# Sample attention with 32 rows and columns for each branch and pair of key/value heads

## The edit

Scores and attend are computed for each branch and pair of key/value groups by itself. In the score, each product has the 32 query columns of its pair in place of 64, and writes 32 rows of the result in place of 64 rows that the second pair adds to. In the attend, each product has the 32 columns of probabilities of its branch and pair and the 128 columns of values of its pair; before, it had 64 and 256. The result's rows then have 2 groups of 64 columns in place of 4, and VectorE's weighted sum over the groups goes over 2.

```diff
-    c[:, C_GRP:C_GRP + KVH] = (r[:, None] // 16) % KVH == np.arange(KVH)[None]
+    c[:, C_GRP:C_GRP + 2] = (r[:, None] // 16) % 2 == np.arange(2)[None]
...
+def sample_rows(y, u):
+
+    return slice(y * 64 + u * 32, y * 64 + u * 32 + 32)
...
     for h in range(2):
-        for u in range(2):
-            for y in range(2):
-                pe.matmul(ps[y * 64:y * 64 + 64, h, 0:HALF], s.qst[:, u, :], s.kT[:, y, u, h * HALF:(h + 1) * HALF],
-                          start=(u == 0), stop=False)
+        for y in range(2):
+            for u in range(2):
+                pe.matmul(ps[sample_rows(y, u), h, 0:HALF], s.qst[:, u, u * 32:u * 32 + 32],
+                          s.kT[:, y, u, h * HALF:(h + 1) * HALF], start=True, stop=False)
...
-    both = (slice(0, 64), slice(64, P))
     for n in range(NPAGE):
         for y in range(2):
-            pe.matmul(ps[both[y], 0, 0:KVW], s.pT[:, n, both[y]], s.vn[:, y, n, :], start=(n == 0), stop=False)
+            for u in range(2):
+                pe.matmul(ps[sample_rows(y, u), 0, 0:P], s.pT[:, n, sample_rows(y, u)],
+                          s.vn[:, y, n, u * P:(u + 1) * P], start=(n == 0), stop=False)
     for y in range(2):
-        pe.matmul(ps[both[y], 0, 0:KVW], s.pT[0:SAMP, 4, both[y]],
-                  s.at.qkv[0:SAMP, 4, (VS, VW)[y]:(VS, VW)[y] + KVW], start=False, stop=True)
+        for u in range(2):
+            col = (VS, VW)[y] + u * P
+            pe.matmul(ps[sample_rows(y, u), 0, 0:P], s.pT[0:SAMP, 4, sample_rows(y, u)],
+                      s.at.qkv[0:SAMP, 4, col:col + P], start=False, stop=True)
...
-    dve.tensor_tensor(s.tmp, ps[:, 0, 0:KVW].rearrange("p (g d) -> p g d", g=KVH),
-                      s.mcoef[:, :].unsqueeze(2).broadcast_to([P, KVH, DH]), ALU.mult).then_inc(s.res_step, 1)
+    dve.tensor_tensor(s.tmp, ps[:, 0, 0:P].rearrange("p (g d) -> p g d", g=2),
+                      s.mcoef[:, :].unsqueeze(2).broadcast_to([P, 2, DH]), ALU.mult).then_inc(s.res_step, 1)
```

More of the change, by code:

```diff
@@ L59 @@
 C_GRP = C_COLM + DB * SAMP
-C_SUM = C_GRP + KVH
+C_SUM = C_GRP + 2
 C_KB = C_SUM + P
@@ L1452, in __init__ @@
         self.pcT = whi[:, 2400:2464]
-        self.tmp = whi[:, 2464:2720].rearrange("p (g d) -> p g d", g=KVH)
+        self.tmp = whi[:, 2464:2592].rearrange("p (g d) -> p g d", g=2)
         self.vn = wlo[:, 704:2752].rearrange("p (y n c) -> p y n c", y=2, n=NPAGE)
@@ L1458, in __init__ @@
         self.mx2, self.mx = sb("s_max2", [P, 2]), sb("s_mx", [P, 2])
-        self.sums, self.coef, self.mcoef = sb("s_sums", [P, 2]), sb("s_coef", [P, 2]), sb("s_group_coef", [P, KVH])
+        self.sums, self.coef, self.mcoef = sb("s_sums", [P, 2]), sb("s_coef", [P, 2]), sb("s_group_coef", [P, 2])
         names = ("s_page_in", "s_vc_turned", "s_vc_moved", "s_filled", "s_k_landed", "s_v_landed", "s_k_turned",
@@ L1671, in sample_vector_probs @@
     dve.wait_ge(s.coefs, 4 * b + 3)
-    dve.tensor_scalar(s.mcoef[:, :], core.const[:, C_GRP:C_GRP + KVH], s.coef[:, 0:1], None, ALU.mult
+    dve.tensor_scalar(s.mcoef[:, :], core.const[:, C_GRP:C_GRP + 2], s.coef[:, 0:1], None, ALU.mult
                       ).then_inc(s.coefs, 1)
```

## What the kernel has to compute

```python
def _attend(q, k, v, mask):
    s = jnp.einsum('...tgrd,...sgd->...tgrs', q, k).astype(jnp.float32) * HEAD_DIM ** -0.5
    p = _masked_softmax(s, mask[..., :, None, None, :])
    return jnp.einsum('...tgrs,...sgd->...tgrd', p.astype(v.dtype), v)
...
o = gates[..., 0:1] * o_c + gates[..., 1:2] * o_s + gates[..., 2:3] * o_w
```

## Baseline

| | before |
|---|---|
| median time, us | 1754.53 |
| span of the profiled execution, us | 1750.5 |
| TensorE busy (PE), us | 1584.0 (90%) |
| TensorE weight loads (PEld), us | 1274.7 (73%) |
| VectorE busy, us | 782.7 (45%) |
| ScalarE busy, us | 621.7 (36%) |
| GpSimd busy, us | 599.0 (34%) |

### Its profile

The page is one execution under the profiler, slowest core; times in us unless marked ns, Lnnn a source line. Parts: engine busy times, 40 slices in busy tenths (PEclk is TensorE's granted clock), DMA queues, the critical chain, the costliest instruction groups (busy, mean ns, idle before and its releaser), DMA issues. The chain is left out here.

```text
span 1750.5 us, 33723 instructions
## 1 busy us (share of the span) xinstructions
PE 1584.0 (90%) x13100; PEld 1274.7 (73%) x13100; DVE 782.7 (45%) x1341; ACT 621.7 (36%) x1111; POOL 599.0 (34%) x458
## 2 busy tenths in 40 slices
PE   5989967988879889999999988999967999999997
PEld 4668855656657667888888876877755788888886
DVE  2643145455555346644442244354355554443323
ACT  4433222323323344333332144435435433333222
POOL 3023200101110325655553325323142665555330
PEclk9999976989989898999999998999989999999999
DMA  9623046211112421333343222333221133334311
GB/s 214 158 73 95 27 130 236 76 49 49 48 48 73 121 61 37 109 96 95 96 128 100 77 59 60 118 102 118 94 66 56 58 99 96 96 100 118 98 39 52
DMA packets 227444, 158.62 MB, mean 91 GB/s; under 512 B 12810, under 2 KB 221354, under 8 KB 227010
## 3 DMA queue, kind: packets, MB, share of 16 engines
q1 hardware_dynamic: 225484, 151.48, 29.4%
q0 software_dynamic: 1856, 5.70, 1.5%
HBM read 146.46 MB, written 19.02 MB: 95 GB/s over the span
## 5 line engine op out<-in xcount | busy, mean ns | idle before, releaser
L282 POOL TENSOR_TENSOR wlo<-wst,whi 128x1024 bf16<-128x1024 f32 (+1 forms) x180 | 417.3, 2322 | 517.9 <-ACT whi L271 517.9
L298 PE MATMUL ps<-hhi,whi 128*128 128x272 f16 x1760 | 493.0, 280 | 21.4 <-PEq L184 21.4
L299 PE MATMUL ps<-hlo,whi 128*128 128x272 bf16 x1760 | 493.0, 280 | 0.0
L300 PE MATMUL ps<-hhi,wlo 128*128 128x272 f16 x1760 | 493.0, 280 | 0.0
L271 ACT CAST whi<-wst 128x1024 f16<-128x1024 f32 (+1 forms) x180 | 197.3, 1103 | 190.0 <-PE ps L300 179.4
L298 PEld LDWEIGHTS ps<-hhi,whi 128*128 128x128 f16 x1760 | 172.8, 98 | 56.0 <-issue 22.7
L299 PEld LDWEIGHTS ps<-hlo,whi 128*128 128x128 f16 x1760 | 172.7, 98 | 34.3
L298 PE MATMUL ps<-g_hi,whi 128*128 128x272 f16 x704 | 196.5, 279 | 0.0
L299 PE MATMUL ps<-g_lo,whi 128*128 128x272 bf16 x704 | 196.5, 279 | 0.0
L300 PE MATMUL ps<-g_hi,wlo 128*128 128x272 f16 x704 | 196.5, 279 | 0.0
L300 PEld LDWEIGHTS ps<-hhi,wlo 128*128 128x128 bf16 x1760 | 172.8, 98 | 32.5
(11 more groups left out here) (410 smaller groups left out, 2604.5 us busy)
## 6 DMA issues: line engine op xcount, KB each, us to landing
wst<-in_ffn_w_up SPq DMA_DIRECT2D x88, 512.0 KB, 3.7
wst<-in_ffn_w_down SPq DMA_DIRECT2D x32, 704.0 KB, 4.7
wst<-in_gla_w_in SPq DMA_DIRECT2D x24, 512.0 KB, 3.7
wst<-in_nsa_w_in SPq DMA_DIRECT2D x20, 512.0 KB, 3.5
out_win_s<-in_state_win_kv SPq DMA_DIRECT2D x8, 1016.0 KB, 17.0
chunks<-in_cache_nsa_kv SPq DMA_DIRECT2D x16, 256.0 KB, 25.9
chunks<-in_cache_nsa_kv POOLq DMA_DIRECT2D x16, 256.0 KB, 21.5
wst<-in_cache_nsa_kv SPq DMA_DIRECT2D x32, 128.0 KB, 2.2
```

Of the source, the lines that this page charges most:

```text
L282: pool.tensor_tensor(core.wlo[:, k, 0:w], core.wst[:, k, 0:w], core.whi[:, k, 0:w], ALU.subtract).then_inc(core.w_lo, 1)
L298: pe.matmul(out, a_hi, b_hi, start=start and j == 0, stop=False)
L299: pe.matmul(out, a_hi, b_lo, start=False, stop=False)
L300: last = pe.matmul(out, a_lo, b_hi, start=False, stop=stop and j == n - 1)
```

## Expected

TensorE was taken to bound the prompt-attention loop; score 0.8, attend 0.7 and new rows 0.25 us made 1.75 us per sample, 14 for eight. Nine tenths kept, 12.5 us, gave 1742 us, range 1736 to 1749.

## On the chip

New time over old: 0.9902, so faster.

After the change the kernel takes 1737.68 us, the median of 4 runs (1737.08 to 1740.5), against 1754.59 us (1754.51 to 1755.96): 16.9 us less, ratio 0.9902 with a 95% interval of 0.989 to 0.9915, that is 14.9 to 19.3 us. The profiled execution was the longest of these four, at 1740.5 us, so the spans of the two profiles differ by less (11.7 us) than the medians do.

The account below looks back on a forecast made before the run.

Parts of the forecast that it names:

- TensorE bounds the loop: Prompt-attention loop: TensorE is busy 15.10 of 16 us, so score and attend time on it is paid nearly in full.
- Float32 on 32 columns overlaps like the 16-bit products of the projection: Score and attend: four groups of 32 work together as in the projection's quarters, about 0.028 us per instruction.
- 0.8 us for the score: Each sample's score: the spacing of its 16 starts halves, 15 x 0.055 = 0.8 us saved.
- 0.7 for the attend: Each sample's attend: twice the instructions, half the columns, 31 x 0.028 + 0.3 = 1.15 us in place of 1.87.
- 0.25 for the new rows: Each sample's new rows, 4 instructions taking 0.65 us before: about 0.25 us saved.
- The tenth that was taken off for new waits: Prompt-attention loop: some of TensorE's gain becomes waits for row maxima; nine tenths of 14 us kept, 12.5 us.
- VectorE counted for nothing: VectorE's product and sum shrink to 128 elements, but it then idles 3.05 us until the prompt's attend ends: no gain.
- The prediction's way to 1770 us: Rival: fp32 instructions keep 0.11 us spacing; score stays, attend's 20 added cost 16 us, 1770 us; slower side 0.04.
- Its milder form: Rival: only the attend is held by its weight loads; 7 us of gain left, 1747 us; no chance of its own.

## Afterwards

### Why the prediction was right, and where its terms were off

**The main cause.** The kernel got faster because four groups of 32 columns of TensorE now work at once on a sample's score and attend, where two groups of 64 did, in a loop in which TensorE is the busy engine. One sample's score fell from 1.98 to 1.06 us, its attend from 1.87 to 1.01 and its new rows from 0.58 to 0.35: 16.1 us for eight samples, and 16.9 us were measured (1754.59 to 1737.68 us). Two readings show that it is the overlap and not that a narrower product is cheaper. In the trace, the score's instructions started two at a time, some 0.23 us from pair to pair, and now start four at a time, again some 0.23 us from four to four; that is also what one such instruction takes on all 128 columns of TensorE (1.83 us for eight). And with the same products sorted so that the four of one column group follow each other, the attend took 2.39 us and the kernel 1750.02 us. That order hardly moved the score (1.08 us), so for the score the first reading carries the cause.

**TensorE bounds the loop.** The prediction read this from 15.10 busy us in a stretch of 16. It held: after the change the answering stretch shows 15.05, and over seven samples TensorE's busy time fell by 13.4 us while the stretch became 12.9 us shorter. In a round of one sample at a granted clock of 1.00 in both kernels, all of the 2.0 us arrive (28.55 to 26.52 us).

**Float32 on 32 columns overlaps like the 16-bit products of the projection.** The prediction took this from products that stream 256 columns and start four to every 0.11 us (0.12 in the two rows it read, 0.11 in those that follow in the trace). The overlap held: 32 instructions in 1.01 us are 0.032 us each, against the 0.028 that was counted. But these stream 128 columns, so for each column they take about twice as long as the 16-bit ones. The prediction gave no reason why the spacing of 256 columns should hold for 128, and that the two came out so close is in part luck. The attend before would have given a reason: 1.87 / 16 = 0.117 us for each instruction, and with half the columns on twice the groups a quarter of it, 0.029. The Trainium skill, "TensorEngine Tiling (Array Packing)", section "Key Properties", says that different tiles of the array can load weights and multiply in parallel. The trace agrees: four instructions of the attend on four groups take 0.126 us, and one such instruction on all 128 columns 0.12. The Trainium skill, "TensorEngine Tiling (Array Packing)", section "When to Use Tiling", gives 2× column tiling for 64 columns and 4× for 32; an estimate from these figures is a factor of 2 between the two. The score's own factor in the traces is 1.98 / 1.06 = 1.87.

**The sizes were a little low.** The prediction had 0.8 us for the score, 0.7 for the attend and 0.25 for the new rows, 1.75 in all; the trace has 0.92, 0.86 and 0.23, together 2.01. The score's term counted 15 spacings between 16 starts and took the last instruction's end from its modelled length; the next work's start, 392.00 in the trace of before, gives the full 1.98 us that could be halved. For the attend it kept 0.3 us for the drain at the end (its terms add up to 1.17 us, which it wrote as 1.15), and 1.01 us is all that there is, drain included.

**The tenth that was taken off for new waits was hardly lost to waits.** The prediction let some of the gain turn into waits for row maxima. TensorE's wait of 0.84 us for one is still 0.84 us after, and its idle time over seven samples went from 35.2 to 35.7 us. From the first turning of a sample's keys to the first product of the projection behind the attention, which holds all eight samples, the profiles have 293.6 us (299.0 to 592.6) before and 278.9 (303.6 to 582.5) after: 14.7 of the 16.1 us. Of the missing 1.4, some 1.1 lie in the one round that ran at a lower granted clock than before (0.82 against 0.90), and some 0.2 in the last sample, behind which TensorE waits 1.77 us for VectorE in place of 1.11. So nine tenths of the gain did arrive in this pair of profiles, but mostly for another reason than the one that was forecast. Terms 0.26 us too small for each sample (2.1 us in all) and the tenth (some 1.4) bring the 12.5 us that were forecast to 16.0. The 0.9 us from there to the measured 16.9 lie within its interval of 14.9 to 19.3 us and are not explained.

**VectorE counted for nothing.** The prediction gave the smaller product and sum on VectorE no value, because VectorE idles behind them until the prompt's attend ends. With the sum stretched to 256 elements again, 3.5 us more on VectorE, the kernel took 1737.57 us against 1737.68: no difference. It held for seven of the eight samples; at the last one TensorE does wait for VectorE, 2.21 us with the long sum and 1.77 with the short one, so there the saving is worth 0.44 us.

**The slower side.** The prediction's way to 1770 us was that an instruction keeps its spacing of 0.11 us whatever its width. The spacing fell to 0.032 us in the attend, so it did not arise. (Its own terms, 20 instructions of 0.11 us for eight samples, give 17.6 us where it wrote 16.) Its milder form, in which the attend alone is held by its weight loads, falls with the run in which the attend alone was changed, which gave 9.0 us.

### What to carry to other kernels

Where products need only 32 of TensorE's columns and TensorE bounds the stretch, give each its own group of 32 and interleave the groups: here this nearly halved the time of products that were half zeros or half unused, even where it doubled the number of instructions. The order is part of the change: with four products in a row on one group the attend became slower (2.39 us) than with the wider products (1.87 us). To size such a gain, take the time from the first start to the next work's start on the same engine, for in a stream without breaks that whole stretch counts. To check it, compare stretches at the same granted clock.

### What the runs showed of the hardware that was not expected

The part of the kernel ahead of the change differs between executions: with the same code, the last of the projection's quarters started 224.4 to 230.0 us after the first instruction in six profiles, and the granted clock over the first 100 us was between 0.88 and 1.00. A gain of a few microseconds is therefore better read from a stretch between two marks inside the kernel than from the difference of two spans, and best from one that has the same granted clock in both.
